# Softmax sums of an attention sweep: moved to their values' partitions by DMA, and inverted there in place

**Profiler page.** One profiled execution on the slowest core, in us unless ns is written; L12 is line 12 of the kernel. 1 busy time (PEld: TensorE's weight loads), 2 busy tenths in 40 slices (PEclk: granted clock), 3 DMA queues, 4 the chain that ended last, 5 costly groups with the idle time before them and its releaser, 6 DMA issues. The chain is left out here.

```text
span 4732.7 us, 70843 instructions; the slowest of 8 cores (4713.6 to 4732.7 us)
## 1 busy us (share of the span) xinstructions
PE 4157.6 (88%) x20160; PEld 1594.7 (34%) x20160; DVE 2371.7 (50%) x3630; ACT 2688.3 (57%) x3492; POOL 1189.2 (25%) x1274
## 2 busy tenths in 40 slices
PE   4765769999999999999867658899999999999988
PEld 2322223333333333333323223233333333333333
DVE  5864634535353545455359647445444444444443
ACT  3645745666666666663136557556666666666621
POOL 4751320303030303031147413212121211112121
PEclk9878979999999999999989889899999999999999
DMA  7985493535353535254445552524242424242332
GB/s 159 168 151 92 64 177 101 130 94 133 91 136 87 141 83 145 74 149 112 142 128 149 146 72 72 149 79 138 72 134 72 138 76 135 82 127 85 120 124 101
DMA packets 474258, 547.65 MB, mean 116 GB/s; under 512 B 328480, under 2 KB 363296, under 8 KB 473120
## 3 DMA queue, kind: packets, MB, share of 16 engines
q1 hardware_dynamic: 367360, 489.56, 35.4%
q0 software_dynamic: 106528, 53.55, 10.1%
HBM read 436.78 MB, written 125.83 MB: 119 GB/s over the span
## 5 line engine op out<-in xcount | busy, mean ns | idle before, releaser
L1028 ACT ACTIVATE s_pt<-p_psS 128x1024 bf16<-128x1024 f32 x2048 | 1980.9, 1021 | 1245.4 <-PE p_psS L975 1245.0
L988 PE MATMUL p_psO<-s_pt,s_V 128*128 128x512 bf16 x4096 | 1067.2, 383 | 3.1 <-DVE s_oS L1040 2.1
L952 PE MATMUL p_pA<-s_h2T,s_wr 128*128 128x512 bf16 x2816 | 715.8, 385 | 90.5 <-DMA s_h2T<-s_h 69.2
L975 PE MATMUL p_psS<-s_q,s_kT 64*128 64x512 bf16 x4096 | 646.1, 386 | 105.2 <-ACT s_pt L1028 64.5
L952 PE MATMUL p_pB<-s_h2T,s_wr 128*128 128x512 bf16 x2816 | 705.0, 381 | 2.7 <-DVE s_aT L1125 2.5
L1119 DVE SCALAR_TENSOR_TENSOR s_sg<-s_sg,p_pA 128x512 f32<-128x512 f32 x352 | 242.2, 688 | 891.7 <-ACT s_sg L1019 891.2
L988 PEld LDWEIGHTS p_psO<-s_pt,s_V 128*128 128x128 bf16 x4096 | 392.7, 98 | 480.2 <-issue 49.2
L467 PE MATMUL p_pz<-s_w_in,s_xT 128*128 128x512 bf16 x1536 | 379.8, 409 | 143.0 <-DMA s_xT<-s_xb 143.0
L1195 POOL TENSOR_TENSOR s_sqa<-s_y 128x512 f32<-128x512 f32 x48 | 51.8, 1079 | 1594.3 <-DVE s_y L1053 1594.3
L952 PEld LDWEIGHTS p_pA<-s_h2T,s_wr 128*128 128x128 bf16 x2816 | 254.3, 98 | 495.4 <-issue 245.2
L952 PEld LDWEIGHTS p_pB<-s_h2T,s_wr 128*128 128x128 bf16 x2816 | 258.1, 98 | 387.5 <-issue 118.2
(11 more groups left out here) (112 smaller groups left out, 3702.1 us busy)
## 6 DMA issues: line engine op xcount, KB each, us to landing
s_wr<-wgu_d SPq DMA_DIRECT2D x352, 512.0 KB, 3.6
s_wr<-wo_d SPq DMA_DIRECT2D x64, 512.0 KB, 3.3
out<-s_xo SPq DMA_DIRECT2D x64, 512.0 KB, 3.4
s_xd<-out SPq DMA_DIRECT2D x64, 512.0 KB, 3.7
out<-s_xd SPq DMA_DIRECT2D x64, 512.0 KB, 2.8
s_xs<-x SPq DMA_DIRECT2D x32, 512.0 KB, 4.8
s_xo<-x SPq DMA_DIRECT2D x32, 512.0 KB, 5.5
s_xs<-out SPq DMA_DIRECT2D x32, 512.0 KB, 3.8
```

Source lines behind the costliest of these rows:

```text
L952: mm = e.matmul(out=(pA if kind == "g" else pB)[:], lhsT=w[:, col:col + 128], rhs=h2T[:, m, :], start=(m == 0), stop=(m == 7))
L975: mm = e.matmul(out=psS[k % 2][:, e_ * 512:(e_ + 1) * 512], lhsT=kT[64 * e_:64 * e_ + 64, kt * 128:(kt + 1) * 128], rhs=q[b % 2][64 * e_:6 ...
L988: mm = e.matmul(out=psO[:, e_ * 512:(e_ + 1) * 512], lhsT=V[:, kt, 64 * e_:64 * e_ + 128], rhs=pt[k % 4][:, e_ * 512:(e_ + 1) * 512], star ...
L1028: e.activation(out=pt[k % 4][:], in_=psS[k % 2][:], func=AF.Exp, scale=0.125).then_inc(p_done.h, 1)
```

**Timings so far.**

| | before |
|---|---|
| time, median of 3 runs | 4742.47 us |
| its lowest run | 4735.81 us |
| profiled execution, time | 4734.29 us |
| profiled execution, span of the slowest core | 4732.7 us |
| spans of the 8 cores | 4713.6 to 4732.7 us |
| mean granted TensorE clock of the 8 cores | 0.961 to 0.965 |
| busy: TensorE matmul, ScalarE, VectorE, GpSimd | 88%, 57%, 50%, 25% |
| DMA: share of 16 engines of the hardware queue, of the software queue | 35.4%, 10.1% |

**Computes.**

```python
def gqa_attention(q, k, v, g_q, g_k, tabs):
    ...
    def block(qblk):
        sc = jnp.einsum('bqkgd,bskd->bkgqs', qblk, k).astype(jnp.float32) * scale
        p = jax.nn.softmax(sc, axis=-1).astype(v.dtype)
        return jnp.einsum('bkgqs,bskd->bqkgd', p, v)
...
    y = jnp.concatenate([rmsnorm(y_f, g_mix[:a0]),
                         rmsnorm(y_s, g_mix[a0:a1]),
                         rmsnorm(y_a, g_mix[a1:])], axis=-1)
    return y @ w_out

def swiglu(h, w_gate, w_up, w_down):
    return (jax.nn.silu(h @ w_gate) * (h @ w_up)) @ w_down
```

**Patch.** The sums travel by two DMAs, issued by SyncE in slot 1 once oS is written, from the partitions where they stand in oS to the partitions of their values in rec. VectorE then takes the reciprocal of rec in place, on all 128 partitions at once, in slots 3 to 6 in place of 2 to 5. The multiplication moves from slot 6 to slot 7, the gain and GpSimd's squares from slot 7 to slot 8.

```diff
@@ -735,6 +735,7 @@
+                sums_land = sems(32 * 32)
@@ -808,6 +809,13 @@
                 def sync_slot(e, s):
 
+                    if s % 16 == 1 and 17 <= s <= 16 * 32 + 1:
+                        g = s // 16 - 1
+                        e.wait_ge(oS_done.h, oS_done(g + 1))
+                        if g:
+                            e.wait_ge(mul_done.h, mul_done(g))
+                        e.dma_start(out=rec[0:64, :], in_=oS[64:128, 0:512]).then_inc(sums_land.h, 16)
+                        e.dma_start(out=rec[64:128, :], in_=oS[0:64, 512:1024]).then_inc(sums_land.h, 16)
                     for it in ended[s]:
@@ -1038,20 +1046,19 @@
                         e.tensor_copy(out=oS[:], in_=psO[:]).then_inc(oS_done.h, 1)
-                    if 2 <= s % 16 <= 5 and 18 <= s <= 16 * 32 + 5:
-                        g, part = s // 16 - 1, s % 16 - 2
+                    if 3 <= s % 16 <= 6 and 19 <= s <= 16 * 32 + 6:
+                        g, part = s // 16 - 1, s % 16 - 3
                         cols = slice(part * 128, part * 128 + 128)
-                        e.wait_ge(oS_done.h, oS_done(g + 1))
-                        e.reciprocal(out=rec[0:64, cols], in_=oS[64:128, cols])
-                        e.reciprocal(out=rec[64:128, cols], in_=oS[0:64, 512 + part * 128:640 + part * 128]).then_inc(rec_done.h, 1)
-                    if s % 16 == 6 and 22 <= s <= 16 * 32 + 6:
+                        e.wait_ge(sums_land.h, sums_land(32 * (g + 1)))
+                        e.reciprocal(out=rec[:, cols], in_=rec[:, cols]).then_inc(rec_done.h, 1)
+                    if s % 16 == 7 and 23 <= s <= 16 * 32 + 7:
                         g = s // 16 - 1
                         e.wait_ge(rec_done.h, rec_done(4 * g + 4))
...
-                    if s % 16 == 7 and 23 <= s <= 16 * 32 + 7:
+                    if s % 16 == 8 and 24 <= s <= 16 * 32 + 8:
@@ -1182,8 +1189,8 @@
-                        if s % 16 == 7 and 23 <= s <= 16 * 32 + 7:
-                            g = (s - 7) // 16 - 1
+                        if s % 16 == 8 and 24 <= s <= 16 * 32 + 8:
+                            g = (s - 8) // 16 - 1
```

**After the run.** The kernel now needs 0.70% more time.

| | before | after |
|---|---|---|
| time, median | 4745.56 us | 4775.78 us |
| ratio to before, 95% interval | | 1.0070 (1.0051 to 1.0089) |
| profiled execution: span of the slowest core | 4732.7 us | 4773.4 us |
| spans of the 8 cores, mean | 4721.9 us | 4754.8 us |
| busy: TensorE matmul, ScalarE, VectorE, GpSimd | 88%, 57%, 50%, 25% | 87%, 56%, 43%, 25% |

The kernel became 0.7% slower, about 33 us by the ratio and by the mean spans, though VectorE has nearly 300 us less to do (246 us in the reciprocals; another 34 us in the multiplication and the gain, for which no run shows the reason).

A forecast was written before the change was run, and what follows sets the result against it. The prediction took TensorE to bound the kernel where the change acts. From 4742 us it took 15 us of waits for VectorE and 3 us at h2T, added 5 us for queueing: about 4729 us, range 4706 to 4750.

The forecast's parts named there:

- which the row sums have room for: In the slot order: the multiplication and the squares come one slot later, with room in the row sums; no cost priced.
- over 5 us to land: From the end of the copy in slot 1 to the reciprocal in slot 3: over 5 us, so VectorE should seldom wait.
- 5 us were allowed for queueing: Added term: some small transfers stand in the queue ahead of an h2T transpose or a weight chunk, 5 us.
- A typical landing time of 3.5 us: For the 128 added transfers of 128 KB each: transfers of 512 KB and the transposes land in 3.5 us here.
- The rival that the forecast named: Sums land after slot 3 begins, VectorE stands before the evictions: 0.6 us in each of 64 sweeps, about 4780 us; no separate chance.
- The joined reciprocal: On VectorE: one reciprocal over all partitions takes about the same 0.95 us, so 256 x 0.95 = 242 us less.
- Little of it lay on the path: Of the 242 us less of VectorE, little lies on the path, since TensorE bounds the kernel there.
- the 13 us net that the sum had: Whole kernel: 4742 - 15 - 3 + 5, about 4729 us.
- the 15 us of the sum: About half of TensorE's waits for VectorE, at gate products, down products and Fourier evictions, credited as some 15 us.
- The wait before the down products: TensorE waited 11.2 us for VectorE before the down products; about half of such waits was credited.
- The 3 us that it credited to the wait for h2T: Of the 69.2 us wait, a reciprocal stands in front only in each layer's first chunk, worth 2 or 3 us.

**Why the prediction was wrong.**

The forecast was 4729 us, 0.3% faster, range 4706 to 4750; the kernel took 4775.78 us, 0.7% slower (interval 0.51 to 0.89%).

**Main cause.** The change puts GpSimd's squares of y (the normalised attention output) one slot later, and in GpSimd's program they so slip behind the DMA issues of that slot. It costs in slot 104 of each layer, where these are a load of the down product's weights (w_down) and, in layer 0, also a weight cast, 512 KB each. Before, the squares, which wait for VectorE, held those transfers back until the last transpose of h2T, the input of the gate products, was on its way. After, in layer 0, the transfers go out 1 to 2 us ahead of it, and on the slowest core it lands in 34 us, not 19 (on the eight cores in 33.8 to 36.4 us, not 7.3 to 25.0). TensorE, which can't begin the gate products without it, waits 32.5 us there in layer 0 and 13.2 in layer 1 (mean of the cores), 17.3 and 3.2 before. With this delay alone put into the old kernel it took 1.0061 (1.0047 to 1.0075) of the time before. With the squares put ahead of the loads again, all else of the change kept, the ratio was 0.9993 (0.9979 to 1.0008), and with them put ahead in slot 104 alone these waits fell just as far, to 11.2 and 2.5 us. Why the order weighs so much on the transpose (its landing times also differ between cores under one order) no trace shows.

**The step that failed** is the sentence that the multiplication and the squares come one slot later, "which the row sums have room for". The row sums did have room. But the step asked only who waits for the squares, not what stands behind them in the same engine's program: they were also a gate for GpSimd's loads. No term of the sum priced that.

**Second, smaller cause.** The forecast gave the sums over 5 us to land and said that VectorE should seldom wait; 5 us were allowed for queueing. From the end of the copy VectorE took 5.1 us in the median to come to the reciprocal, about 3 us in some sweeps of the Fourier part, and in sweep 4 of each layer it was there at once; the sums had landed 3.0 us after the copy where little was queued. So the step held in 60 sweeps of 64: the slowest core has 9 waits, five of them under 1 us. It failed most in the sweep (sweep 4, slot 81) whose sums are ready just as SyncE sends the first output-projection weights: in layer 0 the small transfer landed after 16 us, VectorE stood 23 us in order in front of the row sums, and TensorE 18 us behind it. With this sweep's sums taken by VectorE alone, without a transfer, slots 81 to 97 of the two layers took 12 us less (mean of the cores). A typical landing time of 3.5 us was used for a moment at which 3.5 MB were ahead in the queue. The rival that the forecast named, late sums with VectorE in order in front of the evictions, had the right mechanism for this smaller part, but spread over 64 sweeps instead of in one a layer; that its 4780 us lies near the measured time is chance, since the larger part came from GpSimd's order. The two other long waits, 17 and 15 us in the first sweep of each layer, fell where they cost little: slots 17 to 81 of each layer became 4 to 5 us shorter all the same.

**What was right.** The joined reciprocal costs what a half one did, 941 ns against 948 and 946, and 246 us of them left VectorE. Little of it lay on the path: the Fourier parts and the stretch between the layers became 13 us shorter, the waits for the gate product's bank fell from 18.0 to 10.4 us. With both causes taken away the mean span of the cores was 17.8 us under that in the profile of before, and 12.2 us under the average of the kernel before on the same chip, close to the 13 us net that the sum had. The gain was real; it was outweighed by about 46 us (34 and 12, mean of the cores) between slots 81 and 113 of the two layers.

That the net came so close is in part luck. In that same kernel (one execution, mean of the cores) TensorE waited 16.3 us less for VectorE's evictions of the Fourier work (42.4 against 58.7) and 7.2 us less for the gate product's bank, together more than the 15 us of the sum. The wait before the down products, of which the forecast credited half as well, did not move (11.2 against 11.3). The 3 us that it credited to the wait for h2T did not come: that wait was 69.5 us against 65.7, of which 5.0 us more in layer 0 behind slot 113, about the 5 us that the sum allowed for queueing. And 6.1 us more of waiting for VectorE to free pA after the output projection, in sweeps 6 to 31 of the two layers, stood in no term.

**Left open.** In layer 0, sweeps 6 to 31, every kernel with the transfers is 5 to 6 us slower than before, and the one without is not. TensorE waits for h2T about 5 to 6 us more there, and in layer 1, where no casts for a next layer run, only 1 to 2 us more. That the sums' traffic meets those casts fits this and is not shown. With the order restored in slot 104 alone, the waits for h2T went as with all squares first, but the time came to 1.0025 of before (mean span of the cores 1.7 us above before's on that chip); the rest is not explained.

**What to carry to other kernels.**

When a step of an in-order engine is moved by a slot, list what stands behind it in that engine's program, DMA issues above all: a wait may be what keeps a bulk transfer out of the way of an urgent one. Price a small new transfer for the moment at which it is sent, by what the same queue was given just before, and put no in-order wait for it ahead of an eviction that TensorE needs. A change whose busy time says 240 us less can be decided by a few single waits; laying the two traces side by side at a recurring instruction finds them.

**What the runs showed of the hardware that was not expected.**

- A 128 KB transfer between partitions landed in 2.2 us at best, 2.4 in the median and 17.5 at most; behind 3.5 MB of the same queue it took 16.2 us.
- A transpose sent 1 to 4 us behind two software-queue transfers of 512 KB took 33.8 and 34.7 us to land, and its issue alone held SyncE for 8.13 and 15.79 us; with the same transfers 4 us behind it, 9.8 and 4.88 us (21 to 23 us to land on three other cores). The transpose is on the hardware queue and those two on the software queue, so it is not their order in one queue. In a stretch of 20 us that begins 6 to 7 us before its issue, the packets of the hardware queue took 38.9% of the 16 engines' time in the kernel before and 14.4% in the changed one. The Trainium skill, page "DMA: Bandwidth & Descriptors", section "Queues, rings and completion order", says that a DMA engine takes turns between the queues it has work for, packet by packet; that both queues' packets ran on the 16 engines in those 20 us agrees with this; how the turns were taken no trace here shows.
- TensorE came out of the long wait at the lower of its two clock levels, 1.2 GHz: of 2.4 GHz the granted share was 0.55 in the 35 us around the wait, in which TensorE was busy for 3.58 us, and 0.51 in the 5 us behind it, and the first eight matmuls took 3.57 us, against 1.89 us for the eight after a wait of 2.84 us:

```profile
676.00:711.00 35.00, 3.58 (x14) 0.86 (x11) 2.00 (x4) 3.88 (x4) 6.84 (x9) 0.55 1.10 182
711.00:716.00 5.00, 5.00 (x14) 1.79 (x13) 0.69 (x1) 0.60 (x1) 0.00 (x0) 0.51 0.01 3
```

```profile
2109.91 1.89 PE L960 MATMUL p_pA<-s_h2T,s_wr 128*128 128x512 bf16 x8 [2.84 <-DMA s_h2T<-s_h]
```

The columns of the first fence are the stretch, its length, the busy time of TensorE's matmuls and weight loads, VectorE, ScalarE and GpSimd, the granted clock, the share of the DMA engines and GB/s. So this long wait cost more than its own length, 1.68 us more in those eight matmuls.
